# Plain f32 for the projections of a hybrid RWKV-7 / latent-attention block on 8 Trainium2 cores: six raw weight units and one h instead of split fp32r halves

## The chip, the cores and the metric

The kernel runs on all 8 cores of one Trainium2 chip. The time is device microseconds of the slowest core. Each core computes 64 of the 512 output rows; there is no traffic between cores, and each core reads all the weights from HBM.

## What is computed

One layer on x (1, 512, 2048), all in float32 (cut to what matters):

```python
mod = (silu_c @ w_mod[l] + b_mod[l])[:, None, :]          # 6 * 2048 columns
shift_m, scale_m, gate_m, shift_f, scale_f, gate_f = jnp.split(mod, N_MOD, axis=-1)
h = rms_norm(x, g_pre_mix[l]) * (1.0 + scale_m) + shift_m
p = h @ w_in[l]
y_rwkv = rwkv7_mixer(p[..., :RWKV_COLS], ...)             # 16 heads of 64, state recurrence
y_mla = mla_mixer(p[..., RWKV_COLS:], ...)                # latent attention, chunk-causal
o = jnp.concatenate([y_rwkv, y_mla], axis=-1) @ w_out[l]
x = x + gate_m * rms_norm(o, g_post_mix[l])
h = rms_norm(x, g_pre_ffn[l]) * (1.0 + scale_f) + shift_f
o = conv_ffn(h, w_ffn_up[l], conv_w[l], conv_b[l], w_ffn_down[l])
x = x + gate_f * rms_norm(o, g_post_ffn[l])
```

## The kernel before

Three programs follow one another on each core: `stage_mix`, `stage_attention` and `stage_ffn`. Each engine has its own list of instructions, written in Python in the order in which it runs, and semaphores join the lists. There is no scheduler; what stands in a list behind a wait waits too. All weight loads go through SP's queue, in its order.

`stage_mix` has three parts.

*Input stage.* x lies in the tile `z` as 16 blocks of 128 channels by 512 tokens. The modulation is a sum on VectorE: for each of its 96 rows of 128 channels SP loads 1 MB (`load_mod`, three buffers) and `sum_mod` (L750) multiplies it by silu(c) and sums it. For block n the rows 2n and 2n+1 give shift and scale; GpSimd scales z by 1/rms, ScalarE's `made` applies gain and shift into `tmp`, VectorE's `mask` (L756) zeroes the tokens before the sequence's start, and TensorE's `block` (L1043, L1047) multiplies the block with piece n of `w_in` (960 KB, three buffers, `load_piece`) in plain f32: the r, gate and lora columns for the core's own tokens with h as the weights, and five groups of 128 columns for all 512 tokens with the piece as the weights. Besides, ScalarE rounds each block to `h_hi` (fp32r), and VectorE's `low_part` (L760) writes the remainder `h_lo`.

*Products.* The rest of `w_in` comes in 40 units of eight 128x128 tiles (512 KB, tile `w_raw`, two buffers). ScalarE rounds a unit to `w_hi` (`round_unit`, L553), GpSimd subtracts to get `w_lo` (`remainder`, L533), and TensorE's `product` computes each tile's product as three fp32r matmuls, w_hi*h_hi + w_hi*h_lo + w_lo*h_hi, of 512 columns each (L1075; L1071 for the eight units of attention's query part). A stage of four units is `STAGE_PRODUCTS` = 96 such matmuls. The first half stage (`values_ahead`) runs between the input stage and pair 0.

*Pairs.* Eight pairs of heads (`pair(p)`) run the chunked recurrence in many small matmuls of 64x64 tiles (L1006, L1014, L1022, L1030 and others), with copies on ScalarE and masks on VectorE between them. In the gaps TensorE's `fill(gap)` runs the products of the stage that pair p + 2 needs, as many as `SHARE` gives that gap: `fill("start")` behind the pair's first small products, two for each of five levels, then `solve`, `solved`, one for each of seven chain steps, and `end`. The rows of modulation left (eight a pair) are summed by VectorE there. In pair 7 the stage has ten units instead of four, and no next pair is prepared.

`stage_attention` computes the latent attention for the core's tokens. `stage_ffn` multiplies with w_out (16 units of 1 MB through 16 slots, L1735 and L1784), norms, gates and adds (`total` L1767, L1774; root on ScalarE; `residual` on VectorE), turns the rows (L1799, L1806), and runs the feed-forward in 11 groups of eight up units (L1821, L1828) and four down units (L1735). `mod_rows` (L1748) spreads the gates' modulation over the rows by 16 small matmuls: for gate_m behind unit 2, for gate_f behind unit 12, and VectorE multiplies them into `gm` and `gf`. SP refills a slot when the unit in it is `used`.

## Time and profile before

| | |
|---|---|
| median of 3 runs | 1214.52 us (1211.93 to 1216.82) |
| the profiled execution's own time | 1216.71 us |
| its span, slowest core (core 5) | 1214.9 us (others from 1198.5) |
| TensorE busy | 1081.8 us, 89% of the span |
| VectorE busy | 550.1 us, 45% |
| ScalarE busy | 317.3 us, 26% |
| GpSimd busy | 126.6 us, 10% |
| the 40 remainders on GpSimd (L533) | 101.0 us |
| the 40 roundings on ScalarE (L553) | 42.3 us |
| HBM read | 309.79 MB, 256 GB/s over the span |

The span runs from the first to the last instruction of the core. Busy times of different engines overlap. In order of time: input stage to about 196 us, first products to 221 us, eight pairs to 676 us, attention to 766 us, output projection and norms to 834 us, feed-forward to the end. In the rows below L12 is line 12 of the kernel, "[x <-A L34]" is the idle time ahead of an instruction and who ended it, and a plain f32 matmul leaves two records (x10 for five matmuls), an fp32r one leaves one.

### The profile page before, as it was taken

The numbers are of one execution on the slowest core, as the hardware profiler recorded it, in microseconds if no ns is written. First come the engines' busy times: TensorE is split into PE (matmuls) and PEld (weight loads), VectorE is DVE, ScalarE is ACT, GpSimd is POOL, SyncE is SP. The second block draws the span as 40 slices with busy tenths as digits, with TensorE's granted clock in tenths as the row PEclk, the third lists the DMA queues.
The fourth block names the chain that finished last, engine by engine and source line by source line (L and its number), as shares of the span: only waits on it lengthen the run. The fifth ranks groups of instructions, "written<-read, shape, count | busy, mean of one in ns | idle before, by whom it ended". The sixth has DMA issues, their size and how long they took to land. (4 is left out here: it accounts for less than half of the span.)

```text
span 1214.9 us, 24514 instructions; the slowest of 8 cores (1198.5 to 1214.9 us)
## 1 busy us (share of the span) xinstructions
PE 1081.8 (89%) x10990; PEld 592.3 (49%) x10990; DVE 550.1 (45%) x892; ACT 317.3 (26%) x621; POOL 126.6 (10%) x63
## 2 busy tenths in 40 slices
PE   4468778999999999899978798997999999998985
PEld 1133335777787767677756465323333333333322
DVE  6656673787877778587755324012111111111012
ACT  3311113534353434344332223102111111111002
POOL 0311101211211112021243000000000000000000
PEclk9789998999999999899997699997999999999999
DMA  9999994355745555455672592697999999999996
GB/s 287 317 287 342 343 314 173 99 208 187 249 176 197 213 183 194 164 196 188 207 261 90 187 357 105 206 340 276 320 333 344 341 333 344 340 335 343 337 339 229
DMA packets 47657, 312.43 MB, mean 257 GB/s; under 512 B 5312, under 2 KB 5312, under 8 KB 15296
## 3 DMA queue, kind: packets, MB, share of 16 engines
q1 hardware_dynamic: 46688, 308.24, 73.6%
q10 hardware_dynamic: 864, 2.62, 0.7%
q8 instruction: 87, 1.43, 0.5%
q14 instruction: 18, 0.15, 0.0%
HBM read 309.79 MB, written 1.05 MB: 256 GB/s over the span
## 5 line engine op out<-in xcount | busy, mean ns | idle before, releaser
L750 DVE CUSTOM_DVE_ANT_0 work<-work,vec 128x2048 f32<-128x2048 f32 x96 | 245.0, 2559 | 54.5 <-DMA work<-in_w_mod 54.1
L2020 DVE SCALAR_TENSOR_TENSOR ff_gate<-banks,vec,ff_gate 128x64 f32<-128x64 f32 x88 | 24.3, 277 | 316.6 <-ACT ff_val L1927 316.6
L533 POOL TENSOR_TENSOR w_lo<-w_raw,w_hi 128x1024 fp32r<-128x1024 f32 x40 | 101.0, 2528 | 421.1 <-ACT w_hi L553 421.1
L1075 PE MATMUL banks<-h_hi,w_hi 128*128 128x512 f32 x256 | 112.8, 441 | 5.5 <-POOL w_lo L533 3.9
L1075 PE MATMUL banks<-h_hi,w_lo 128*128 128x512 f32 x256 | 110.7, 433 | 0.0
L1075 PE MATMUL banks<-h_lo,w_hi 128*128 128x512 f32 x256 | 105.6, 412 | 0.0
L1821 PE MATMUL banks<-work,ff_h 128*64 128x512 f32 x352 | 87.0, 615 | 2.2 <-DMA work<-in_w_up 1.6
L1043 PE MATMUL banks<-piece,work 128*128 128x512 f32 (+1 forms) x96 | 47.9, 645 | 45.7 <-DVE work L756 45.7
L1047 PE MATMUL banks<-work,piece 128*128 128x512 f32 x160 | 71.7, 595 | 0.0
L1916 ACT ACTIVATE ff_u<-banks 128x512 f32<-128x512 f32 x11 | 6.6, 597 | 249.4 <-PE banks L1828 249.4
L1043 PEld LDWEIGHTS banks<-piece,work 128*128 128x128 f32 x96 | 20.7, 228 | 78.8 <-issue 40.5
L1075 PEld LDWEIGHTS banks<-h_hi,w_hi 128*128 128x128 f32 x256 | 49.2, 192 | 19.5 <-issue 7.3
L1075 PEld LDWEIGHTS banks<-h_lo,w_hi 128*128 128x128 f32 x256 | 49.3, 193 | 13.6 <-issue 3.9
L1075 PEld LDWEIGHTS banks<-h_hi,w_lo 128*128 128x128 f32 x256 | 49.2, 192 | 13.3 <-issue 2.0
L924 DVE COPY_PREDICATED work<-con,banks 128x512 f32<-128x512 int32 x32 | 24.1, 752 | 64.8 <-PE banks L1014 64.8
L1735 PE MATMUL banks<-work,ff_hid 128*64 128x512 f32 x192 | 44.7, 600 | 7.5 <-DMA work<-in_w_down 6.0
L553 ACT ACTIVATE w_hi<-w_raw 128x1024 fp32r<-128x1024 f32 x40 | 42.3, 1057 | 26.9 <-PE banks L1047 13.1
L1821 PE MATMUL banks<-stream_z,ff_h 128*64 128x512 f32 x192 | 46.4, 604 | 2.4 <-DMA stream_z<-in_w_up 2.2
L1828 PE MATMUL banks<-work,ff_h_halo 128*32 128x256 f32 x704 | 48.0, 391 | 0.0
L1047 PEld LDWEIGHTS banks<-work,piece 128*128 128x128 f32 x160 | 30.7, 192 | 31.8 <-issue 30.9
L1821 PEld LDWEIGHTS banks<-work,ff_h 128*64 128x64 f32 x352 | 22.2, 138 | 47.6 <-issue 43.9
L562 ACT ACTIVATE work<-z,mod,gs 128x512 f32<-128x512 f32 x16 | 13.0, 814 | 123.8 <-DVE gs L876 118.7
(306 smaller groups left out, 1604.4 us busy)
## 6 DMA issues: line engine op xcount, KB each, us to landing
work<-in_w_mod SPq DMA_DIRECT2D x96, 1024.0 KB, 7.1
work<-in_w_up SPq DMA_DIRECT2D x44, 1024.0 KB, 19.0
stream_z<-in_w_up SPq DMA_DIRECT2D x24, 1024.0 KB, 26.1
work<-in_w_down SPq DMA_DIRECT2D x24, 1024.0 KB, 28.9
w_raw<-in_w_in SPq DMA_DIRECT2D x40, 512.0 KB, 5.6
piece<-in_pieces SPq DMA_DIRECT2D x16, 960.0 KB, 11.2
stream_late<-in_w_up SPq DMA_DIRECT2D x10, 1024.0 KB, 24.0
stream_spare<-in_w_up SPq DMA_DIRECT2D x10, 1024.0 KB, 24.4
```

Source lines behind the costliest of these rows:

```text
L533: pool.tensor_tensor(m["w_lo"][:, u % 2, :], m["w_raw"][:, u % 2, :], m["w_hi"][:, u % 2, :].bitcast(F32), ALU.subtract).then_inc(s["lo_re ...
L553: act.activation(m["w_hi"][:, u % 2, :], m["w_raw"][:, u % 2, :], ACT.Copy).then_inc(s["hi_ready"], 1)
L562: act.activation(tmp[:, n % 4, :], z[:, n, :], ACT.Identity, scale=m["gs"][:, n:n + 1], bias=m["mod"][:, n:n + 1]).then_inc(s["made"], 1)
L750: dve.tensor_tensor_reduce(buf[:, u % MSLOTS, :], buf[:, u % MSLOTS, :], silu[:], 1.0, vec(m, "b_mod", c), ALU.mult, ALU.add, accum_out=m[ ...
L924: dve.copy_predicated(by_head(TQ[l]), int_masks(f"m{LEVELS[l]}"), of_heads(3, 0)).then_inc(s["t"], 1)
L1043: pe.matmul(bank[3 + j][:, 0:part.stop - part.start], h[:, OWN], w[:, part], start=n == 0, stop=n == KD - 1)
L1047: mm = pe.matmul(b[:], w[:, at_:at_ + P], h, start=n == 0, stop=n == KD - 1)
L1075: mm = pe.matmul(tile[:], w[:, u % 2, i * P:(i + 1) * P], h[:, k_, :], start=k_ == 0 and n % 3 == 0, stop=k_ == KD - 1 and n % 3 == 2)
L1735: mm = pe.matmul(bank[i][HALF[h], :], lhs, stream[SLOT_OF(n)][:, cols(2 * i + h)], start=first, stop=last)
L1821: pe.matmul(bank[b][HALF[h], :], h2[:, k, :], w[:, cols(2 * x + h)], start=k == 0, stop=k == KD - 1)
L1828: mm = pe.matmul(bank[b_halo][quad(j), 0:T // 2], h2_halo[:, k, :], w[:, at_:at_ + T // 2], start=k == 0, stop=k == KD - 1)
L2020: dve.scalar_tensor_tensor(out=tile[:, j, :], in0=tokens(j)[:, b, off:off + CH], scalar=conv(n, w + tap), in1=tile[:, j, :], op0=ALU.mult, ...
```

## The change

All products become plain f32, one matmul a tile, from the raw unit and one masked `h`. So `h_hi`, `h_lo`, `w_hi` and `w_lo`, and ScalarE's, VectorE's and GpSimd's work on them, are gone; `w_raw` gets six buffers, and a unit is loaded when the unit six before it has been used. `UNIT_PRODUCTS` falls from 24 to 8, a stage from 96 to 32 matmuls, and `SHARE` gets new numbers (10, 8, 3, 4, 5, 3, 1 become 2, 3, 1, 1, 2, 1, 0). In the input stage VectorE's mask moves between the two sums of a row pair, `block` reads `h`, ScalarE's `made` waits for the mask of four blocks before, and SP loads the modulation rows ahead of the piece. In `stage_ffn` the rows of gate_f are made behind the first total, into banks 0 and 1, and VectorE multiplies them in behind h2.

```diff
@@ constants and tiles
-UNIT_PRODUCTS = 3 * 8
+UNIT_PRODUCTS = 8
+RAW_SLOTS = 6
-        m["h_hi"], at = mem.put("h_hi", [P, KD, T], F32R, mem.h)
-        m["h_lo"], at = mem.put("h_lo", [P, KD, T], F32R, at)
-        m["w_raw"], at = mem.put("w_raw", [P, 2, UNIT], F32, mem.ring)
-        m["w_hi"], at = mem.put("w_hi", [P, 2, UNIT], F32R, at)
-        m["w_lo"], at = mem.put("w_lo", [P, 2, UNIT], F32R, at)
+        m["h"], _ = mem.put("h", [P, KD, T], F32, mem.h)
+        m["w_raw"], _ = mem.put("w_raw", [P, RAW_SLOTS, UNIT], F32, mem.ring)
-SHARE = {"start": 10, "first": 8, "second": 3, "solve": 4, "solved": 5, "chain": 3, "end": 1}
+SHARE = {"start": 2, "first": 3, "second": 1, "solve": 1, "solved": 2, "chain": 1, "end": 0}
@@ SP
-                if u >= 2:
-                    sp.wait_ge(s["lo_ready"], u - 1)
+                if u >= RAW_SLOTS:
+                    sp.wait_ge(s["unit_used"], u - RAW_SLOTS + 1)
...
@@ ScalarE, GpSimd
-                act.activation(m["w_hi"][:, u % 2, :], m["w_raw"][:, u % 2, :], ACT.Copy).then_inc(s["hi_ready"], 1)
-                pool.tensor_tensor(m["w_lo"][:, u % 2, :], m["w_raw"][:, u % 2, :], m["w_hi"][:, u % 2, :].bitcast(F32),
-                                   ALU.subtract).then_inc(s["lo_ready"], 1)
-                act.activation(m["h_hi"][:, n, :], tmp[:, n % 4, :], ACT.Copy).then_inc(s["hi"], 1)
@@ VectorE, input stage
-                dve.tensor_tensor(tmp[:, n % 4, :], tmp[:, n % 4, :], valid[:], ALU.mult).then_inc(s["masked"], 1)
+                dve.tensor_tensor(m["h"][:, n, :], tmp[:, n % 4, :], valid[:], ALU.mult).then_inc(s["masked"], 1)
-                for u in (2 * n, 2 * n + 1):
-                    sum_mod(u)
+                sum_mod(2 * n)
+                if n >= 1:
+                    mask(n - 1)
+                sum_mod(2 * n + 1)
...
-                if n >= 1:
-                    mask(n - 1)
-                if n >= 2:
-                    low_part(n - 2)
@@ TensorE, products and their counts ahead of pair 0
-                    pe.wait_ge(s["lo_ready"], u + 1)
+                    pe.wait_ge(s[f"raw_loaded{u % RAW_SLOTS}"], 16 * (u // RAW_SLOTS + 1))
-                    k_, i = KD // 2 * half + n // 3, n // 3
-                    mm = pe.matmul(tile[:], w[:, u % 2, i * P:(i + 1) * P], h[:, k_, :],
-                                   start=k_ == 0 and n % 3 == 0, stop=k_ == KD - 1 and n % 3 == 2)
+                    k_ = KD // 2 * half + n
+                    mm = pe.matmul(tile[:], w[:, n * P:(n + 1) * P], h[:, k_, :], start=k_ == 0, stop=k_ == KD - 1)
-            values_ahead(8)
+            values_ahead(3)
...
@@ feed-forward, TensorE
-                if k == 12:
-                    pe.wait_ge(s["gate_m"], NB + 1)
-                    mod_rows(5 * KD, 4)
             total(TOTAL, 0, 2, "sq", "total")
+            pe.wait_ge(s["scaled"], NB)
+            mod_rows(5 * KD, 0)
             total(TOTAL2, 4, 6, "sq2", "total2")
@@ feed-forward, VectorE: the two products move behind h2
-                dve.tensor_tensor(gf[:, cols(i)], bank[4 + i][:], gf[:, cols(i)], ALU.mult).then_inc(s["gate_f"], 1)
+                dve.tensor_tensor(gf[:, cols(i)], bank[i][:], gf[:, cols(i)], ALU.mult).then_inc(s["gate_f"], 1)
```

How the lists move is shown at three places. Line numbers are those of each kernel itself, so that a line of after is 40 to 62 lower than the same one of before.

TensorE in a pair, the first level (L1084 `decay`, L1091 to L1096 `small`, L1014 the first level's products, L1173 the turned values). Before:

```order
L1084 MATMUL banks<-work,z 128x512
L1075 MATMUL banks<-h_hi,w_hi 128x512
L1075 MATMUL banks<-h_lo,w_hi 128x512
L1075 MATMUL banks<-h_hi,w_lo 128x512
...
L1091 MATMUL banks<-con,work 128x128
L1093 MATMUL banks<-work,z 128x66 x2
L1096 MATMUL banks<-con,z 128x2 x4
L1014 MATMUL banks<-z,work 64x64 x16
L1075 MATMUL banks<-h_lo,w_hi 128x512
```

After:

```order
L1022 MATMUL banks<-work,z 128x512
L1014 MATMUL banks<-h,w_raw 128x512 x2
L1029 MATMUL banks<-con,work 128x128
L1031 MATMUL banks<-work,z 128x66 x2
L1034 MATMUL banks<-con,z 128x2 x4
L957 MATMUL banks<-z,work 64x64 x16
L1014 MATMUL banks<-h,w_raw 128x512 x3
```

Ten split matmuls behind `decay` are now two plain ones, and the eight behind the first level's products are three.

SP's queue at the start of the input stage (`load_mod` L466, `load_piece` L459; after L465 and L458). Before:

```order
L466 DMA work<-in_w_mod 128x2048 x3
L459 DMA piece<-in_pieces 128x1920 x3
L466 DMA work<-in_w_mod 128x2048 x5
L459 DMA piece<-in_pieces 128x1920
L466 DMA work<-in_w_mod 128x2048
L498 DMA rotary_tables<-work 128x1024
L466 DMA work<-in_w_mod 128x2048
L459 DMA piece<-in_pieces 128x1920
```

After:

```order
L465 DMA work<-in_w_mod 128x2048 x3
L458 DMA piece<-in_pieces 128x1920 x2
L465 DMA work<-in_w_mod 128x2048 x3
L458 DMA piece<-in_pieces 128x1920
L492 DMA rotary_tables<-work 128x1024
L465 DMA work<-in_w_mod 128x2048 x4
L458 DMA piece<-in_pieces 128x1920
```

Ahead of the fourth piece stood eight modulation rows, and now ten; and the stage ends with two pieces in a row.

TensorE in the feed-forward between the last unit of w_out and the second total. Before:

```order
L1735 MATMUL banks<-stream_spare,y_mla 64x512 x4
L1784 MATMUL banks<-stream_spare,ff_yh 32x512 x4
L1767 MATMUL banks<-ff_stat,con 64x1 x4
L1774 MATMUL banks<-ff_stat,con 32x1 x4
L1767 MATMUL banks<-ff_stat,con 64x1 x4
```

After:

```order
L1673 MATMUL banks<-stream_spare,y_mla 64x512 x4
L1722 MATMUL banks<-stream_spare,ff_yh 32x512 x4
L1705 MATMUL banks<-ff_stat,con 64x1 x4
L1712 MATMUL banks<-ff_stat,con 32x1 x4
L1686 MATMUL banks<-con,mod 64x128 x16
L1705 MATMUL banks<-ff_stat,con 64x1 x4
```

The sixteen matmuls of `mod_rows` now stand between the two totals; before, the same row (L1748) stood behind unit 12 of w_out.

## Rows read from the trace of the kernel before

**Rows 1.** The page, its head.

```profile
span 1214.9 us, 24514 instructions; the slowest of 8 cores (1198.5 to 1214.9 us)
```

**Rows 2.** Windows: us, busy (instructions) of each engine, clock, DMA share, GB/s.

```profile
50.00:70.00 20.00, 18.38 (x42) 8.78 (x43) 14.48 (x18) 4.00 (x6) 4.07 (x3) 0.87 0.76 244
80.00:160.00 80.00, 63.31 (x142) 27.74 (x141) 51.01 (x59) 10.84 (x17) 10.95 (x8) 0.94 1.00 338
175.00:185.00 10.00, 7.15 (x14) 2.83 (x13) 7.97 (x10) 1.96 (x3) 0.00 (x0) 0.83 0.53 191
300.00:400.00 100.00, 98.45 (x1684) 74.62 (x1675) 77.53 (x109) 41.03 (x77) 16.64 (x7) 1.00 0.59 207
700.00:730.00 30.00, 30.00 (x142) 19.25 (x141) 7.61 (x7) 7.99 (x14) 0.00 (x0) 1.00 0.95 348
```

**Rows 3.** TensorE's timeline, starts of pairs: start, us, line, tiles, [idle before].

```profile
220.92 1.63 PE L1022 MATMUL banks<-z 64*64 64x64 f32 x96 [1.88 <-DVE z L735]
...
328.37 1.63 PE L1022 MATMUL banks<-z 64*64 64x64 f32 x96 [0.16 <-issue]
...
381.95 1.63 PE L1022 MATMUL banks<-z 64*64 64x64 f32 x96 [0.16 <-issue]
...
605.76 1.63 PE L1022 MATMUL banks<-z 64*64 64x64 f32 x96 [0.16 <-issue]
...
676.31 1.12 PE L1307 MATMUL banks<-con,work 128*128 128x128 f32 x4 [0.78 <-DVE work L991]
```

**Rows 4.** TensorE's timeline, split products, then plain matmuls of the input stage.

```profile
331.36 0.40 PE L1075 MATMUL banks<-h_lo,w_hi 128*128 128x512 f32 x1
...
333.21 0.40 PE L1075 MATMUL banks<-h_hi,w_hi 128*128 128x512 f32 x1
...
55.65 4.46 PE L1047 MATMUL banks<-work,piece 128*128 128x512 f32 x10
59.94 1.02 PE L1043 MATMUL banks<-piece,work 128*128 128x512 f32 x2
```

**Rows 5.** TensorE's waits, 219 to 680 us: total us, times, longest.

```profile
PE banks L1213 <- issue: 4.9, 1, 4.9
PE banks L1075 <- POOL w_lo L533: 3.9, 1, 3.9
PE banks L1071 <- POOL w_lo L533: 3.5, 4, 0.9
PE banks L1286 <- ACT work L710: 2.2, 1, 2.2
```

**Rows 6.** Windows in pair 7.

```profile
630.00:656.00 26.00, 20.25 (x311) 15.51 (x310) 11.60 (x14) 6.37 (x10) 6.75 (x2) 0.87 0.47 178
656.00:676.00 20.00, 17.83 (x107) 10.56 (x107) 9.47 (x6) 4.56 (x12) 8.73 (x3) 0.50 0.09 27
```

**Rows 7.** Timelines of VectorE and TensorE, last blocks, first product.

```profile
180.62 0.68 DVE L756 TENSOR_TENSOR work<-work 128x512 f32<-128x512 f32 x1
...
181.36 4.11 PE L1043 MATMUL banks<-piece,work 128*128 128x512 f32 x6 [2.85 <-DVE work L756]
...
189.60 2.31 PE L1043 MATMUL banks<-piece,work 128*128 128x512 f32 x6
191.75 4.46 PE L1047 MATMUL banks<-work,piece 128*128 128x512 f32 x10
...
200.91 0.76 PE L1075 MATMUL banks<-h_hi,w_hi 128*128 128x512 f32 x1 [1.56 <-DVE z L735]
```

**Rows 8.** Gate rows, gap before the second total, its window, VectorE's gate products.

```profile
810.06 1.97 PE L1748 MATMUL banks<-con,mod 128*64 128x128 f32 x32
...
826.41 0.59 PE L1767 MATMUL banks<-ff_stat,con 128*64 128x1 f32 x8 [3.74 <-ACT ff_squares L1889]
...
820.00:838.00 18.00, 11.08 (x88) 7.33 (x80) 7.17 (x20) 8.18 (x23) 0.00 (x0) 0.59 0.73 305
...
821.33 1.29 DVE L1975 TENSOR_TENSOR ff_tmp<-banks,ff_gate_m 128x512 f32<-128x512 f32 x2 [7.97 <-ACT ff_squares L1889]
```

More of the change, by code:

```diff
@@ L486, in _ @@
                 load_mod(u)
-            for n in range(BSLOTS):
+            for n in range(2):
                 load_piece(n)
-            for n in range(KD):
-                for u in (2 * n + MSLOTS, 2 * n + 1 + MSLOTS):
+            for u in range(MSLOTS, 6):
+                load_mod(u)
+            load_piece(2)
+            sp.wait_ge(s["sin_out"], 2)
+            sp.dma_start(d["tables"], tables[:]).then_inc(s["kept"], 16)
+            for u in range(6, 8):
+                load_mod(u)
+            for n in range(BSLOTS, KD):
+                for u in (2 * n + 2, 2 * n + 3):
                     if u < 2 * KD:
                         load_mod(u)
-                    if u % 2 and BSLOTS <= n + 1 < KD:
-                        load_piece(n + 1)
-                if n == 2:
-                    sp.wait_ge(s["sin_out"], 2)
-                    sp.dma_start(d["tables"], tables[:]).then_inc(s["kept"], 16)
+                load_piece(n)
             for j in range(2, 4):
@@ L644, in _ @@
                 identity(dst, "eye_kept")
-            for j in range(2):
-                round_unit(stage_unit(2, j))
             def pair(p):
@@ L699, in pair @@
                 act.activation(TU[:, 0:4, :], four(b_t[:]), ACT.Copy).then_inc(s["tu_a"], 1)
-                if not ahead:
-                    round_unit(stage_unit(LAST_STAGE, 7))
                 for c in range(NCH - 1):
@@ L710, in pair @@
                     act.activation(S[:, c + 1, :], src, ACT.Copy, scale=dCs[:, p % 2, c:c + 1]).then_inc(s["st"], 1)
-                    if ahead and c == 2:
-                        round_unit(stage_unit(p + 3, 0))
-                    if not ahead and c in (1, 3):
-                        round_unit(stage_unit(LAST_STAGE, 8 + c // 2))
                 act.wait_ge(s["yp"], p + 1)
@@ L1031, in to_channels @@
                 return mm
-            def split(part):
-                return ((m["w_hi"], m["h_hi"]), (m["w_hi"], m["h_lo"]), (m["w_lo"], m["h_hi"]))[part]
             def block(n):
@@ L1040, in block @@
                 pe.wait_ge(s[f"piece_loaded{slot}"], 16 * (n // BSLOTS + 1))
-                w, h = m["piece"][:, slot, :], tmp[:, n % 4, :]
+                w, h = m["piece"][:, slot, :], m["h"][:, n, :]
                 for j, part in enumerate(OWN_PARTS):
@@ L2009, in _ @@
                                       m["mod"][:, SHIFT + c:SHIFT + c + 1], ALU.mult, ALU.add).then_inc(s["h2"], 1)
+            dve.wait_ge(s["rows"], 3)
+            for i in range(NB):
+                dve.tensor_tensor(gf[:, cols(i)], bank[i][:], gf[:, cols(i)], ALU.mult).then_inc(s["gate_f"], 1)
             def convolve(g):
```

78 lines of the change are left out of this document (21 added, 57 removed).

## The prediction

> **What bounds the kernel now.** I read the page first, then the windows, then TensorE's timeline and waits, and last the ends of the two stages that the change also touches. The page gives a span of 1214.9 us [rows 1]; the run itself took 1216.71 us, 2.2 us above the median of 1214.52. The windows split it. Up to about 181 us the input stage runs against the load queue: 338 GB/s and DMA share 1.00 from 80 to 160 us, but only 0.76 from 50 to 70 us, so some 4.8 us of transfer time go unused there, and the last bytes of the stage land some 5.3 us after 175 us [rows 2]. In the pairs DMA is at 0.59, VectorE at 78 of 100 us, TensorE at 98 and the clock at 1.00. Pair 2 takes 53.58 us from its first triple of small products at L1022 to the next pair's [rows 3]. So TensorE's list sets the pairs, and of that list 96 matmuls a pair are the split products at L1075 (in pair 7, 48 of them at L1071). Attention and the feed-forward behind them are untouched but for the gate rows, and shift as a whole.
>
> **Pairs 0 to 6: +37.0 us.** A product of one 128x128 weight tile with 512 columns is three fp32r matmuls before the change. Eight of them stand between starts of 331.36 and 333.21 us: 0.231 us each, 0.694 us for the three [rows 4]. Plain f32 of the same shape is in the trace too: the ten records of L1047 (each of its five matmuls leaves two) take 59.94 - 55.65 = 4.29 us, 0.858 us for one matmul, at full clock and back to back [rows 4]. So a product gets dearer by 0.165 us. A pair has 32 of them: +5.28 us, and seven pairs +37.0 us. The small matmuls around them don't change, and each gap still holds a fill. The gap that gets smaller most, the one ahead of a pair's first masks (ten matmuls, 2.3 us, become two, 1.7 us), loses 0.6 us; the last fill of a pair (one matmul) is gone, but TensorE must wait there for ScalarE's copies of y, so I count nothing for it. The 40 roundings on ScalarE, 40 remainders on GpSimd and 16 low parts on VectorE cost nothing today, since TensorE's list covers them everywhere but in pair 7 and the input stage; the cover stays. The weight units come from the same queue, six ahead instead of two, so no transfer of pairs 0 to 6 is later than now.
>
> The bounds of that price are 0 (if the gaps hide it, a rival below) and 4 x 0.231 = 0.925 us for a product, were plain f32 four single reads; I take the L1047 rows, since they are the same shape, tile and clock. The Trainium skill says in "FP8 and Floating Point Precision", TensorE Precision Notes, that true FP32 is four passes through the array, where reduced FP32 is one truncated read. By that rule a product costs 0.925 us, and the whole change would come out 0.067 x 272, some 18 us, slower than my sum. The rows give 3.7 reads and not 4, so I keep 0.858. For the clock: 30 us of dense plain f32 from 700 to 730 us ran at a granted 1.00, which is 2.4 GHz [rows 2], so I expect no loss there.
>
> **Pair 7: -15.3 us.** It takes 676.31 - 605.76 = 70.5 us [rows 3] although it prepares no next pair. Two things stretch it. TensorE waits 3.9 and 3.5 us for remainders on GpSimd and 2.2 us for ScalarE's copy of the state, which sits behind roundings that wait for units: 9.6 us [rows 5]. And the idle engine loses its clock: 0.87 from 630 to 656 and 0.50 from 656 to 676 us, where it was busy for 17.8 us [rows 6]; half of that is 8.9 us, and the stretch before adds some 2. That leaves 49.9 us of work, and its 32 plain products add 5.28: 55.2 us. All three waits go with the rounding. Late next is unit 37, the third last: it is issued behind the last modulation row, after VectorE's fifth sum of the pair, and TensorE wants it at the second step of the chain. I get it landing within about 1 us of its use, so a wait of 0 to 2 us there. Bounds: -9.6 (the waits alone) plus 5.3, and -20.6 plus 5.3; I take the far end, because a clock that isn't lost needs no recovery.
>
> **Input stage: -8.9 us.** Two moves. VectorE's mask of block n-1 now stands between the two sums of row n instead of behind both, and modulation rows are loaded a block earlier against the pieces. In the trace of before, mask 14 starts at 180.62 us, behind the last sum, so block 14 starts at 181.36 with a slow clock, block 15 at 189.60; its first part takes 2.15 and its last 4.29 us, so it ends at 196.0 [rows 7]. After the change the masks of both are ready by about 175 us and the last two loads are pieces 14 and 15. At the start, block 0 begins some 9 us earlier and the wait for its slot no longer holds up the rows behind it in SP's queue, so the 4.8 us of 50 to 70 us are used: last landing 181 - 4.8 = 176.2 us, piece 14 at 960 KB over 338 GB/s = 2.9 us before, 173.3. Two blocks of 6.44 us and some start-up: 187.1 instead of 196.0. Bounds: -4 (only VectorE's order helps) and -14 (a clock that never falls and an earlier piece).
>
> **Between the blocks and pair 0: +3.2 us.** Pair 0 starts 24.9 us after the last block, after a chain through TensorE, ScalarE and VectorE, with a TensorE wait of only 1.88 us at its end [rows 3]. In it stand 16 value products, now 13.7 instead of 11.1 us. The first ones start at 200.91 us after an idle stretch [rows 7], at the half clock, where the plain ones cost double too: three of them 5.1 us, where eight fp32r took 3.5. The keys' norms and the spread behind them so come 2 to 3.2 us later, and VectorE's last 6.4 us with them. The rounding unit ahead of `own` on ScalarE is gone, but the products wait for VectorE's keys there, so that gives nothing. Bounds 0 and +5.
>
> **Gate rows: -4.5 us.** The 16 small matmuls of L1748 at 810.06 us (1.97 us [rows 8]) leave the output projection, which is TensorE-bound, and go to where TensorE idles for 3.74 us before the second total. They wait there for VectorE's two products of the gate with the bank (done at 822.6 us), and queued behind them is only the second total, whose squares are ready at 826.4: no cost, -2.0 us. VectorE's two gate products move behind h2, in idle time, and the first down projection finds them done. Besides, from 820 to 838 us the clock is at 0.59, with TensorE busy for 11.1 of 18 us [rows 8]: about 15 us at 1.2 GHz, worth up to 4.5 us. More work in the gap may keep it up; bounds 0 and -4.5, I take -2.5. Both count in full, since DMA stands still until the first up unit frees a slot.
>
> **Sum.** +37.0 - 15.3 - 8.9 + 3.2 - 4.5 = +11.5 us. Against the profiled 1216.7 that is 1228.2, against the median **1226 us**. With the terms' bounds combined, not all at one end, this case runs from 1219 to 1233. The waits "for issue" inside the pairs (the longest 4.9 us [rows 5]), of which the profile shows no cause, are kept as they are. What a measurement of this kernel can tell from no change is about 0.5%, 6 us.
>
> **Rivals.**
> *A. The gives-back are fuller.* Input stage at its -14 end, clock kept in the feed-forward, fewer issue waits since TensorE's list gets a third shorter in its large records. For: each bound has a row. Against: they have to come together. Some 9 us less: 1217 us. Chance 0.18.
> *B. The gaps of the pairs are set by the handshakes, not by the products, and swallow the dearer ones.* One mechanism: each fill stands between a small matmul group and VectorE's or ScalarE's answer to it; if a gap has at least 0.3 us to spare that the records hide, +37.0 and pair 7's 5.3 vanish and the time is 1226 - 42 = 1184, with half of it hidden 1205; it decides from about 40% hidden on. For: the ends of matmuls are modelled, so a busy TensorE doesn't prove that it works. The Trainium skill says so in "Trainium Kernel Development and Optimization", Performance Expectations: matmul busy time is a bad measure of distance from the limit, because matmuls are pipelined. Against: the starts inside a fill are an even 0.231 us apart [rows 4], and the long list of TensorE's waits has none for VectorE or ScalarE in pairs 0 to 6 but the 1.88 us ahead of pair 0: the three for GpSimd and ScalarE in it [rows 5] are those of pair 7. Chance 0.06; I put it at 1190.
> *C. Pair 7 keeps its waits.* Its units come behind modulation rows in SP's queue, and those wait for VectorE; if units 36 to 39 land 3 us late each, the wait takes the place of the remainder's and the clock falls again. For: the order of the queue is unchanged. Against: the steps of rounding and remainder between landing and use are gone, and six units fit. +15: 1241 us. Chance 0.09.
> *D. A product costs four reads, 0.925 us, in these gaps.* +18: 1244 us. For: the products stand between small matmuls, not back to back as at L1047. Against: the fp32r products stand in the same gaps, and keep their even step there [rows 4]. Chance 0.05.
> The forecast itself has 0.62.
>
> **Range and chances.** The forecast case holds 1219 to 1233; A reaches down to 1212 and half of C to 1240. Low 1212, high 1240. Slower than 1220.6: nearly all of the forecast (0.57), C and D (0.14), a little of A (0.03): 0.74. Within 0.5%: 0.19. Faster than 1208.4: B and a piece of A, 0.07.
>
> **What would show it.** A pair should take 58.9 us, with two records a product, 0.43 us apart, and TensorE still at 98%. Pair 7 should be 54 to 57 us with a clock of 1.00. The last block should end near 187 us and DMA be at 1.00 from 50 to 70 us; pair 0 should start near 215 us; the first up unit comes 10 to 12 us later than now. The forecast is wrong if a pair stays within 2 us of 53.6 (B), if pair 7 is over 65 us (C), if a product takes 0.92 us (D), or if the input stage ends before 183 or after 192 us.

## The result and the profile after

| | |
|---|---|
| the changed kernel | 1236.38 us median of 4 runs (1232.06 to 1238.52) |
| the kernel before, same chip | 1214.52 us median of 3 runs (1211.93 to 1216.82) |
| ratio of after to before | 1.0161, 95% interval 1.0131 to 1.019 |
| forecast | 1226 us, 1212 to 1240 |
| the profiled execution's own time | 1236.63 us, span 1234.8 us (core 6; others from 1218.8) |

(In some executions the cores of one die, whatever the kernel, show a lower granted clock and the time is longer; such runs, here one of the kernel before (1264.8 us) and nine among those of the experiments (1231.5 to 1339.19 us), are left out of all medians, ratios and comparisons.)

The kernel is slower by 1.6%, between 1.3 and 1.9: some 20 us where 11.5 were forecast. The head of the page, and two groups of it:

```profile
span 1234.8 us, 23806 instructions; the slowest of 8 cores (1218.8 to 1234.8 us)
...
PE 1130.4 (92%) x10718; PEld 539.1 (44%) x10718; DVE 505.5 (41%) x876; ACT 269.2 (22%) x565; POOL 30.3 (2%) x23
...
L1014 PE MATMUL banks<-h,w_raw 128*128 128x512 f32 x512 | 264.0, 632 | 5.3 <-DVE z L688 2.7
L703 DVE CUSTOM_DVE_ANT_0 work<-work,vec 128x2048 f32<-128x2048 f32 x96 | 225.8, 2358 | 47.6 <-DMA work<-in_w_mod 47.6
```

GpSimd fell from 126.6 to 30.3 us and ScalarE from 317.3 to 269.2: the remainders and roundings are gone. TensorE, which sets the time, rose from 1081.8 to 1130.4 us. The 512 records of L1014 are 256 plain f32 products, two records each. (L1014, and L1011 for the query part, are now the products, L965 is the start of a pair, L983 and L987 are the block; line numbers are 40 to 62 lower than before.)

The page is one core's. The start of each stage was read from TensorE's timeline on all eight cores, and this table (worked out from it) has the means, in us:

| stretch | before | after | difference | forecast |
|---|---|---|---|---|
| start to the last block's end | 194.3 | 186.9 | -7.4 | -8.9 |
| last block's end to pair 0 | 24.8 | 27.9 | +3.1 | +3.2 |
| pairs 0 to 6 | 382.3 | 423.9 | +41.6 | +37.0 |
| pair 7 | 68.4 | 54.3 | -14.1 | -15.3 |
| attention | 90.4 | 89.5 | -0.9 | 0 |
| output projection | 51.4 | 49.2 | -2.2 | -2.0 |
| its end to the first up unit | 13.9 | 13.9 | 0.0 | -2.5 |
| feed-forward to the end | 382.5 | 382.5 | 0.0 | 0 |
| sum | 1207.9 | 1228.1 | +20.2 | +11.5 |

**The pairs.** Core 5 again, the core of the rows of before: two pair starts next to each other, a fill of three products, and the start and end of pair 7 (TensorE's timeline):

```profile
334.48 1.63 PE L965 MATMUL banks<-z 64*64 64x64 f32 x96 [0.59 <-ACT work L673]
...
349.59 2.84 PE L1014 MATMUL banks<-h,w_raw 128*128 128x512 f32 x6
...
394.79 1.63 PE L965 MATMUL banks<-z 64*64 64x64 f32 x96 [0.59 <-ACT work L673]
...
635.03 1.63 PE L965 MATMUL banks<-z 64*64 64x64 f32 x96 [0.59 <-ACT work L673]
...
689.36 0.66 PE L1245 MATMUL banks<-con,work 128*128 128x128 f32 x4
```

Pair 2 runs from 334.48 to 394.79, 60.3 us, against 53.58 [rows 3]. The shortest pairs take 59.02 us, on every core: +5.45 a pair where +5.28 was forecast. Six records of a fill last 2.84 us to the modelled end of the last; the step between products is 0.858 us (measured below). Ahead of each pair there is now a wait of 0.59 us for ScalarE's copies of y, where it was 0.16 [rows 3]. The windows of an undisturbed pair on core 5, before and after:

```profile
328.37:381.95 53.58, 52.97 (x907) 40.15 (x908) 41.82 (x58) 22.25 (x42) 9.52 (x4) 1.00 0.58 202
```

```profile
394.79:453.80 59.01, 58.00 (x875) 34.21 (x876) 37.43 (x58) 18.34 (x38) 0.00 (x0) 1.00 0.50 181
```

TensorE's busy time went from 52.97 to 58.00 us, and the longer wait is the rest. The last fill, now gone and counted at nothing, may have covered some of that wait; no run tests it.

Pair 7 runs from 635.03 to 689.36, 54.33 us, the same on every core; no wait for a unit is in it.

The windows of core 5 (us, busy and instructions of PE, PEld, DVE, ACT, POOL, then clock, DMA share, GB/s):

```profile
50.00:70.00 20.00, 17.57 (x42) 7.46 (x40) 16.04 (x17) 2.45 (x3) 6.43 (x4) 0.99 1.00 319
80.00:160.00 80.00, 64.56 (x144) 28.29 (x143) 46.59 (x52) 7.35 (x9) 8.85 (x7) 0.94 1.00 340
300.00:400.00 100.00, 96.69 (x1470) 56.72 (x1469) 63.06 (x97) 29.59 (x63) 0.00 (x0) 1.00 0.57 193
656.00:690.00 34.00, 33.55 (x470) 18.68 (x461) 15.55 (x19) 7.58 (x18) 0.00 (x0) 1.00 0.45 157
831.00:849.00 18.00, 12.85 (x120) 9.01 (x120) 8.37 (x22) 8.21 (x23) 0.00 (x0) 0.72 0.91 337
```

From 50 to 70 us DMA went from 0.76 to 1.00 [rows 2]. Pair 7 has a clock of 1.00 where it had 0.50 [rows 6]. The gap behind the output projection is at 0.72 instead of 0.59 [rows 8], and is no shorter for it.

**The input stage's end.** Last blocks of core 5, VectorE's masks and TensorE's block:

```profile
173.58 2.39 PE L983 MATMUL banks<-piece,h 128*128 128x512 f32 x6 [2.13 <-DMA piece<-in_pieces]
173.91 0.69 DVE L709 TENSOR_TENSOR h<-work 128x512 f32<-128x512 f32 x1 [0.89 <-ACT work L545]
...
180.10 2.31 PE L983 MATMUL banks<-piece,h 128*128 128x512 f32 x6
182.24 4.46 PE L987 MATMUL banks<-h,piece 128*128 128x512 f32 x10
```

The last mask is ready at 174.6 us (173.91 + 0.69), and block 14 starts on the landing of its piece, as forecast, at 173.58. The end is 186.7 us on this core, 9.5 earlier than its 196.2; over the cores 7.4.

**The gate rows.** TensorE's timeline of core 5 behind the output projection:

```profile
832.53 0.40 PE L1705 MATMUL banks<-ff_stat,con 128*64 128x1 f32 x8 [1.39 <-ACT ff_squares L1828]
833.11 0.24 PE L1712 MATMUL banks<-ff_stat,con 128*32 128x1 f32 x8 [0.18 <-ACT ff_squares L1828]
833.35 1.97 PE L1686 MATMUL banks<-con,mod 128*64 128x128 f32 x32
837.09 0.40 PE L1705 MATMUL banks<-ff_stat,con 128*64 128x1 f32 x8 [1.77 <-ACT ff_squares L1828]
...
845.02 3.68 PE L1758 MATMUL banks<-work,ff_h 128*64 128x512 f32 x8 [0.54 <-DVE ff_h L1943]
```

The 16 matmuls (L1686) stand where TensorE used to idle for 3.74 us [rows 8], and 1.77 us of idle time are left, ended by ScalarE's squares. The first up matmuls still take 3.68 us at half clock.

**Waits for issue.** This is the largest miss of the sum. A pair that nothing disturbs takes 53.57 us before and 59.02 after. Seven of them make 375.0 and 413.1 us, so 7.3 us of the 382.3 and 10.8 of the 423.9 are something else. TensorE's timeline of core 3 in pair 1, its worst:

```profile
275.01 1.02 PE L1014 MATMUL banks<-h,w_raw 128*128 128x512 f32 x2
279.09 1.12 PE L1014 MATMUL banks<-h,w_raw 128*128 128x512 f32 x2 [3.06 <-issue]
...
283.09 5.10 PE L1014 MATMUL banks<-h,w_raw 128*128 128x512 f32 x6
```

TensorE stands still for 3.06 us with no semaphore to wait for. Behind it three products take 5.10 us to the modelled end instead of 2.84: the clock is at half until about 288 us. The two together make that pair 65.6 us long. The window before the stall, and, from the list of DMA queues for the half microsecond from 276.5 to 277 us, the queue of instructions (packets, MB, share of 16 engines):

```profile
266.00:277.00 11.00, 9.31 (x174) 4.98 (x170) 7.40 (x15) 2.54 (x7) 0.00 (x0) 1.00 0.99 347
```

```profile
q8 instruction: 1, 0.02, 11.6%
```

For 11 us the queue of weight loads runs at a DMA share of 0.99. At 276.7 us, as that burst ends, one packet of 16 KB of instructions is transferred. The packet before it on that queue had come 18.5 us earlier; the median distance is 8 us. TensorE goes on 1.4 us after the packet's end. All 18 waits for issue of more than 1 us in the pairs of the eight cores end 1.2 to 1.6 us after the end of such a packet, and so do the 13 of the kernel before. The DMA share in the 11 us ahead of the packet is 0.91 to 0.99 in the 18 cases, and 0.61 to 0.88 in the 13 of before. That is a coincidence in time so far; two experiments below make it a cause in the changed kernel. For the kernel before, the last experiment leaves it open.

### The profile page after: what moved, and what is told of

It reads as the page before. It is cut to its first block and busy times, and to the rows that moved or that the text cites. A ratio compares the mean times of both kernels' runs of the same rounds, so it can differ in the third digit from the quotient of the medians.

```text
span 1234.8 us, 23806 instructions; the slowest of 8 cores (1218.8 to 1234.8 us)
## 1 busy us (share of the span) xinstructions
PE 1130.4 (92%) x10718; PEld 539.1 (44%) x10718; DVE 505.5 (41%) x876; ACT 269.2 (22%) x565; POOL 30.3 (2%) x23
## 5 line engine op out<-in xcount | busy, mean ns | idle before, releaser
L1014 PE MATMUL banks<-h,w_raw 128*128 128x512 f32 x512 | 264.0, 632 | 5.3 <-DVE z L688 2.7
L703 DVE CUSTOM_DVE_ANT_0 work<-work,vec 128x2048 f32<-128x2048 f32 x96 | 225.8, 2358 | 47.6 <-DMA work<-in_w_mod 47.6
L1014 PEld LDWEIGHTS banks<-h,w_raw 128*128 128x128 f32 x512 | 88.6, 193 | 78.8 <-issue 71.7
L987 PE MATMUL banks<-h,piece 128*128 128x512 f32 x160 | 84.7, 684 | 0.0
L983 PE MATMUL banks<-piece,h 128*128 128x512 f32 (+1 forms) x96 | 48.2, 649 | 24.7 <-DMA piece<-in_pieces 13.7
L987 PEld LDWEIGHTS banks<-h,piece 128*128 128x128 f32 x160 | 35.2, 220 | 38.9 <-issue 37.5
L983 PEld LDWEIGHTS banks<-piece,h 128*128 128x128 f32 x96 | 20.5, 227 | 59.7 <-issue 56.4
L1758 PEld LDWEIGHTS banks<-work,ff_h 128*64 128x64 f32 x352 | 22.2, 138 | 49.2 <-issue 43.2
L957 PEld LDWEIGHTS banks<-z,work 64*64 64x64 f32 x1536 | 27.7, 136 | 25.7 <-issue 25.6
L973 PEld LDWEIGHTS banks<-work 64*64 64x64 f32 x576 | 20.2, 133 | 42.5 <-issue 42.5
L1765 PEld LDWEIGHTS banks<-work,ff_h_halo 128*32 128x32 f32 x704 | 18.5, 110 | 44.3 <-issue 36.9
L957 PE MATMUL banks<-z,work 64*64 64x64 f32 x1536 | 34.4, 226 | 0.4 <-issue 0.2
```

Of the source, the lines that this page charges most:

```text
L703: dve.tensor_tensor_reduce(buf[:, u % MSLOTS, :], buf[:, u % MSLOTS, :], silu[:], 1.0, vec(m, "b_mod", c), ALU.mult, ALU.add, accum_out=m[ ...
L957: mm = pe.matmul(banks[g][o, j:j + CH], lhsT[i, n, :], rhs[i, n, :], start=True, stop=True)
L973: mm = pe.matmul(out[HALF[g]], lhsT[h, n, :], rhs(h, n), start=start, stop=stop)
L983: pe.matmul(bank[3 + j][:, 0:part.stop - part.start], h[:, OWN], w[:, part], start=n == 0, stop=n == KD - 1)
L987: mm = pe.matmul(b[:], w[:, at_:at_ + P], h, start=n == 0, stop=n == KD - 1)
L1014: mm = pe.matmul(tile[:], w[:, n * P:(n + 1) * P], h[:, k_, :], start=k_ == 0, stop=k_ == KD - 1)
```

## The experiments

Chips differ: on those of the experiments the kernel before took 1220 to 1228 us. Stages are therefore compared with a control on the same chip where there is one, in means over the eight cores.

### The kernel before again: the control

> The kernel before once more, as the control for the profiles of this call on the same chip. Input stage to 194 to 196.5 us, pairs 0 to 6 380 to 385 us, pair 7 67 to 70 us (means of the cores). All theories expect the same.

Measured: 1219.97 us; last block at 196.1, pairs 0 to 6 381.6, pair 7 68.1 us, as expected. Input stages end about 2 us later on this chip than in the first profile. The kernel with one read of the products (below), which has the same input stage, gives 196.1 on another chip too.

### The input stage's moves alone

```diff
-                for u in (2 * n, 2 * n + 1):
-                    sum_mod(u)
+                sum_mod(2 * n)
+                if n >= 1:
+                    mask(n - 1)
+                sum_mod(2 * n + 1)
...
-            for n in range(BSLOTS):
+            for n in range(2):
                 load_piece(n)
```

(with the new order of the loads, as in the change; splits, roundings and remainders stay)

> The kernel before with the input stage's two moves alone (mask of the block before between the two sums, modulation rows loaded ahead of the pieces); roundings, remainders and products as before. Theory: the 7.4 us that the last block's end gained in the change come from these two moves, not from the absent roundings and remainders, so the last block ends at 187 us (mean of the cores; 194.3 before) and all behind it shifts by -7 us with nothing else changed. Rival: GpSimd and the remainders' absence gave it (VectorE's sums are 0.2 us shorter each without GpSimd), then the end stays above 191 us.

Measured: the last block ends at 189.9 us (mean of the cores); the same stage without these moves, in the run with one read below, on the same chip, ended at 196.1. That lies between the 187 of the theory and the 191 of the rival, but both took their numbers from another chip. The block's last rows on core 5 of the two:

```profile
185.49 4.46 PE L1049 MATMUL banks<-work,piece 128*128 128x512 f32 x10
```

```profile
193.16 4.45 PE L1047 MATMUL banks<-work,piece 128*128 128x512 f32 x10
```

That is -6.2 us in the mean with all roundings and remainders in place, and the changed kernel's own input stage on that chip (the run without row loads, below) ends at 189.9 as well. So the two moves are the whole gain here. The rest was not better: 1220.94 us beside one run of 1227.79 of the kernel before, with pairs 0 to 6 at 385.2 us.

### One read of each product

```diff
-UNIT_PRODUCTS = 3 * 8
+UNIT_PRODUCTS = 8
...
-                w, h = split(n % 3)
+                w, h = m["w_hi"], m["h_hi"]
```

(w_hi*h_lo and w_lo*h_hi are left out, so the products lose precision; the shares of the gaps are as in the change)

> The kernel before with one fp32r read of each product (w_hi*h_hi); w_hi*h_lo and w_lo*h_hi are left out, all roundings, remainders and loads stay. 64 of a pair's 96 large matmuls go, 14.8 us at 0.231 us each. If TensorE's list sets the pairs down to there: 38.8 us for pairs 0 to 6, some 1108 us in all. Rival, VectorE is close behind: it is busy for 78 % of a pair (41.8 us), so a pair stops at 42 to 46 us, with waits of TensorE for VectorE in it.

Measured: 1170.79 us. Pairs took 45.6 to 56.8 us, 48.9 in the mean, and not 38.8: the rival's side, and beyond it. The window 300 to 400 us of core 5 and a row of its waits in the pairs:

```profile
300.00:400.00 100.00, 88.81 (x1716) 67.28 (x1714) 84.38 (x116) 44.83 (x84) 19.92 (x9) 0.86 0.68 231
```

```profile
PE banks L1014 <- DVE work L924: 10.1, 7, 1.5
```

TensorE now waits for VectorE's masks, and its clock is lower (0.86), which takes back part of what the shorter list gives. Leaving two of three large matmuls out is worth 5.7 us a pair in the mean (a seventh of 382.3 is 54.6, less 48.9), not 14.8. So the split kernel's pairs are not far above the point where other engines set the time. This run says nothing of what is added to TensorE's list; the next one does.

### Every product twice

```diff
+                    if twice:
+                        pe.matmul(tile[:], w[:, n * P:(n + 1) * P], h[:, k_, :], start=k_ == 0, stop=False)
-                    mm = pe.matmul(tile[:], w[:, n * P:(n + 1) * P], h[:, k_, :], start=k_ == 0, stop=k_ == KD - 1)
+                    mm = pe.matmul(tile[:], w[:, n * P:(n + 1) * P], h[:, k_, :], start=k_ == 0 and not twice, stop=k_ == KD - 1)
```

(the sums come out double)

> The changed kernel with each 128x128 by 512 product of the pairs issued twice (sums come out double; the query part not doubled). If the pairs are bound by TensorE's list and a plain f32 product costs 0.858 us in the gaps as well: 59.0 + 32 * 0.858 = 86.5 us for pairs 0 to 6, and pair 7 54.3 + 13.7 = 68.0. If the handshakes had hidden part of the price (rival B of the prediction), the second copy costs more than the first did: then the first's slope of 5.46 / 32 over three reads must differ from the second's. The stalls: if they come at places of the program (instruction memory), their number a pair stays while the time between them grows.

Measured: 1434.13 us. Starts of pairs 1 and 2 on core 5:

```profile
300.69 1.52 PE L965 MATMUL banks<-z 64*64 64x64 f32 x89 [0.59 <-ACT work L673]
...
387.17 1.63 PE L965 MATMUL banks<-z 64*64 64x64 f32 x96 [0.58 <-ACT work L673]
```

86.48 us here; 52 of the 56 distances on the eight cores lie within 0.1 us of 86.49. (86.49 - 59.02) / 32 = 0.858 us for a product, what ten records of the input stage had given [rows 4]. So the gaps hide no part of the price of what is added to the changed kernel. And no wait for issue of over 1 us is left in pairs 0 to 6: the same program places are passed, but each pair's loads are spread over 86 us (DMA share 0.32 instead of 0.57). In pair 7, where 68.0 us were expected, four cores took 68.2 to 68.5; three others, at 71.6, and one, at 69.4, had one such wait of 1.3 to 1.8 us each, behind 11 us at a DMA share of 0.71 to 0.91.

### No modulation rows loaded in the pairs

```diff
                 for n, u in enumerate(mods):
-                    load_mod(u)
```

(VectorE sums what is in its buffers, without waiting for a landing: the gates' modulation is left out)

> The changed kernel without the loads of the modulation rows in the pairs (8 MB of about 10.5 MB a pair); VectorE sums stale buffers, so gates come out wrong. TensorE's list is unchanged. Theory: the waits of 1 to 3 us of TensorE for issue inside pairs, each followed by a stretch at the half clock, are a fetch of its instructions that stands behind these transfers; then they go, pairs 0 to 6 take 7 * 59.0 = 413 to 416 us instead of 424 (mean of the cores), and the run comes out near 1226. Rival: they come from elsewhere (the engine's own sequencer, other traffic), then the pairs still take 420 us or more.

Measured: 1229.39 us, pairs 0 to 6 413.4 us in the mean (413.1 to 413.8), against 7 * 59.02 = 413.1. The window of core 5:

```profile
300.00:400.00 100.00, 97.92 (x1472) 56.99 (x1471) 64.31 (x99) 29.56 (x63) 0.00 (x0) 1.00 0.15 44
```

TensorE's list is the same, its instructions are fetched as often (51 packets between 215 and 650 us against 50), and no wait for issue of over 1 us is left. The rival is out: the waits need the transfers. This does not tell whether their share or their line does it.

### Two raw slots

```diff
-RAW_SLOTS = 6
+RAW_SLOTS = 2
```

> The changed kernel with two raw slots instead of six. It tells what gave pair 7 its 14 us. Theory: the absent rounding and remainder did, and a unit's load (512 KB) fits into the time of the unit before it but for the query units (two products, 1.7 us each): pair 7 takes 54.3 to 60 us and pairs 0 to 6 stay at 59.02 undisturbed. Rival: the six slots did, then pair 7 is at 65 us or more, with waits for units and the clock at the half level again.

Measured: 1291.62 us. The theory falls, in the pairs as much as in pair 7: pairs 0 to 6 take 60 to 73 us each, 65.1 in the mean, and pair 7 65.3. From the waits of core 1, TensorE's in the pairs, then VectorE's from 215 to 720 us:

```profile
PE banks L957 <- DVE work L867: 20.5, 13, 2.7
```

```profile
DVE work L703 <- DMA work<-in_w_mod: 101.2, 24, 8.4
```

and TensorE's timeline in its pair 7:

```profile
686.05 2.08 PE L1011 MATMUL banks<-w_raw,h 128*128 128x512 f32 x2 [4.45 <-DMA w_raw<-in_w_in]
...
697.47 1.14 PE L1014 MATMUL banks<-h,w_raw 128*128 128x512 f32 x2 [2.10 <-DMA w_raw<-in_w_in]
```

With two slots a unit's load waits in SP's queue for a release by TensorE, and the modulation rows queued behind it wait as well. VectorE waits 101 us for rows in the pairs, its masks come late, and TensorE waits 20.5 us for them. So pair 7's 14 us need the absent rounding and the six slots together: without the slots 3 us of them are left (68.4 to 65.3), and every other pair costs another 6 us. In the split kernel a unit leaves its raw slot once the remainder is made, not when its products are done; that this is why two slots are enough there is argued from its list and not tested.

### Both sets of moves without plain f32

```diff
+            pe.wait_ge(s["scaled"], NB)
+            mod_rows(5 * KD, 0)
             total(TOTAL2, 4, 6, "sq2", "total2")
```

(with the rest of the gate rows' move and the input stage's)

> The kernel before with the change's two sets of moves and without its plain f32: input stage (mask between the sums, modulation rows ahead) and gate rows behind the first total. Theory: -6.5 us at the last block's end, -2 us in the output projection, nothing in the gap behind it: ratio to before 0.993, some 8.5 us faster. Rival: the loss of GpSimd's remainders was needed for either, then 0.997 or more.

Measured: 1217.47 us, beside 1219.97 of the control; a second run took 1221.55. By stages against the control: last block -6.0, output projection -1.5, the gap behind it -0.1 us, as the theory has it. But pairs 0 to 6 took 2.2 us more, pair 7 0.8 and the feed-forward 2.6 more (388.3 against 385.7), so 2.5 us (against the control) to 3.7 (the two runs against the median of seven of the kernel before) were left of 8.5. That is a ratio of 0.997, where the theory had 0.993 and the rival 0.997 or more: the stages that were moved gained as the theory has it, so the rival's reason isn't borne out, but the program as a whole gained what the rival had said. The feed-forward's large products are the same in all these kernels and took between 382.5 and 388.3 us in the means of the profiles. Why it gave back part of the earlier start here isn't settled.

### A mixed version

```diff
+                mm = pe.matmul(b_v[:], h_own[:, k_, :], w[:, n * T:(n + 1) * T], start=k_ == 0, stop=k_ == KD - 1)
...
+                    dve.tensor_tensor(h_own, m["h_hi"][:, :, OWN].bitcast(F32), m["h_lo"][:, :, OWN].bitcast(F32),
+                                      ALU.add).then_inc(s["h_own"], 1)
```

(pair 7 alone: the query part in plain f32; SHARE for it 6, 6, 2, 2, 2, 2, 0; q units in the raw slot 1, in z's blocks 6 and 7 and in the places of hi and lo of slot 1)

> A version built from the findings: split fp32r products as before for the 32 products of each of pairs 0 to 6, the input stage's and the gate rows' moves, and in pair 7 the query part's 16 products in plain f32 from raw units (three more places for units, one h of the core's own columns added up by VectorE), so that only two of its ten units are rounded. Theory: input stage -6.5, output projection -2, pair 7 at 54.3 - 16 * 0.165 = 51.7 us (-16.7), pairs 0 to 6 as before: some 25 us faster, ratio 0.979. Rival: the handshakes of pair 7 are no longer covered by its smaller gaps (six fp32r products, 1.4 us, where there were eight) or by VectorE's extra sum, then pair 7 stays at 58 us or more and the ratio is above 0.985.

Measured: ratio 0.9888 (0.9817 to 0.9959), half of what was expected and on the rival's side (above 0.985). Three things took the rest. Pairs 0 to 6 took 387.2 us in the mean against 381.6 of the control; part of that is in pairs 4 and 5, where most waits for issue stand (115.7 against 113.3 us for the two), part in the long pair 0 below. In pair 7, 54.3 to 61.8 us long (57.2 in the mean), TensorE's row of core 2:

```profile
634.47 1.13 PE L1057 MATMUL banks<-z,work 64*64 64x64 f32 x32 [6.12 <-ACT z L703]
```

ScalarE's rounding of unit 35, which waits for the unit's load, stands ahead of the copies of a level, and TensorE needs the copies. And on cores 4 and 5 the last block was late (193.0 us), pair 0 started at 224.0 and 223.3 us instead of 214.0 to 216.2, and took 62.1 and 63.0 us instead of 53.6. The window of core 5 over its pair 0:

```profile
223.00:286.00 63.00, 62.20 (x907) 47.70 (x907) 41.79 (x58) 21.33 (x40) 7.09 (x3) 0.78 0.45 143
```

TensorE is busy throughout, and the clock is at 0.78.

### The changed kernel again, and with its rows paced

```diff
                 for n, u in enumerate(mods):
+                    sp.wait_ge(s[f"mod_landed{(u - 1) % MSLOTS}"], 16 * ((u - 1) // MSLOTS + 1))
                     load_mod(u)
```

> The changed kernel once more, as the control for e8_paced on the same chip: pairs 0 to 6 421 to 426 us (8 to 13 us above 7 * 59.02), pair 7 54.3 us. All theories expect the same.

> The changed kernel; in the pairs SP waits for the landing of one modulation row before it issues the next, so that no more than one row and one or two units (4.5 to 6 us of transfer) are queued at a time, where up to three rows and three units stand in line now (11 us at full rate ahead of each wait for issue). The bytes are the same. Theory: the 16 KB fetches of TensorE's instructions stand behind that line; with a short line they come in time, the waits for issue of over 1 us in the pairs go, and pairs 0 to 6 take 413 to 416 us: 8 to 10 us less than the control. Rival 1: it is the share of transfers and not their line that delays a fetch, then the waits stay and the pairs take 420 us or more. Rival 2: rows now come too late for VectorE, then the undisturbed pair is longer than 59.03.

Measured: the control took 1243.23 us, its pairs 0 to 6 423.2 us. Paced, they took 413.4 us, 0.2 above the undisturbed seven, with the same bytes. No wait for issue of over 1 us is left in them on any core. The window of core 3 that had held the burst:

```profile
266.00:277.00 11.00, 10.08 (x111) 4.94 (x114) 8.47 (x10) 2.35 (x8) 0.00 (x0) 1.00 0.65 229
```

From 220 to 630 us the DMA share of that core is 0.50 in the control and here; in the 11 us of the burst it was 0.99 in the first profile and is now 0.65. So in the changed kernel it is the long line at full share ahead of the fetch that makes it late, and neither the bytes nor the program's place. The ratio to before is 1.0074 (1.0048 to 1.0101) where the changed kernel alone had 1.0161. More could have come of it, as the other cores ended at 1221 to 1228 us and core 4 at 1233: on cores 4 and 7 pair 7 took 63.5 and 62.1 us instead of 54.3. Core 4, a row of its timeline and a window:

```profile
675.91 1.12 PE L1012 MATMUL banks<-w_raw,h 128*128 128x512 f32 x2 [2.08 <-DMA w_raw<-in_w_in]
```

```profile
680.00:695.00 15.00, 14.73 (x85) 6.93 (x84) 0.71 (x3) 1.54 (x6) 0.00 (x0) 0.50 0.00 1
```

The pacing makes the last units late, TensorE waits 2.08 us for one, and then runs the remaining products at half clock: 15 us at 0.50. This is rival C of the prediction, at 8 to 9 us where 15 were put, and here it is the pacing that brings it about.

### The mixed version, paced

```diff
-                    units = [0, 1, 2]
+                    units = [0, 1, 2, 5]
...
+                    sp.wait_ge(s[f"mod_landed{(u - 1) % MSLOTS}"], 16 * ((u - 1) // MSLOTS + 1))
```

> e6_mixed with the same wait between modulation rows, and with the load of unit 35 ahead of units 33 and 34 in SP's queue, so that ScalarE's rounding of it, which held up the copies of level 2 by 1.5 to 6.1 us, finds it landed. Theory: pairs 0 to 6 at 7 * 53.58 + 1 to 3 = 376 to 378 us (387 in e6_mixed, 382 in the kernel before on that chip), pair 7 at 52 to 54 us (57.2 in e6_mixed), all else as e6_mixed: 25 to 30 us faster than before, ratio 0.976 to 0.98, where no core runs its input stage at 0.81. Rival: the split pairs need the loads where they are (two raw slots), then pairs get longer than 53.6 undisturbed.

Measured: 1195.21 us median, ratio 0.9768 (0.9736 to 0.98), 28 us faster than before, and 48 us below the changed kernel's run on the same chip. Pairs 0 to 6 take 380.0 us where 376 to 378 were expected. The waits for issue in pair 4 are gone, but in pair 5 every core still has one of 2.4 to 4.3 us. On core 5:

```profile
488.12 0.34 PE L1288 MATMUL banks<-work,z 64*64 64x2 f32 x7 [4.04 <-issue]
```

It stands at this same line on all eight cores, and the kernel before has one there on all eight cores too (L1213, up to 5.41 us), its control on seven. It also begins again 1.3 to 1.6 us after a packet of instructions, but the DMA share in the 11 us ahead is only 0.66 to 0.80, and pacing didn't remove it. So for this wait the line of loads isn't shown to be the cause; its place in the program is a rival that no run here rules out.

Pair 7 takes 52.3 us on four cores (52 to 54 expected), 55 to 60 on the others. Pair 7 of core 5:

```profile
595.00:647.00 52.00, 50.64 (x839) 33.34 (x842) 30.62 (x40) 11.92 (x25) 3.36 (x1) 1.00 0.62 211
```

No core had a long pair 0. This version beats both kernels.

## Why the prediction was right, and where it was not

The direction held, and the time came out near the upper end of the range, 10 us above the number. It lies above the 1219 to 1233 us of the forecast case itself. It is in the stated range because that was widened to 1240 for half of rival C, units late in pair 7, and C didn't happen. So that the range holds the result is in part luck. Step by step:

*The bound.* That TensorE's list sets the changed kernel's pairs, and that rival B's hidden price was not there, is shown by the doubled products: 0.858 us for each one added, to the third digit.

*Pairs, forecast +37.0, measured +41.6.* The price of a product, taken from the L1047 rows, was right; 0.925 us, four reads, is ruled out by the same run. Of the other 4.6 us, 1.2 are the undisturbed pair's +5.45 instead of +5.28: the wait for ScalarE at the pair's end, counted at nothing, grew from 0.16 to 0.59 us, while TensorE's busy time grew by 5.03 us and not 5.28. Whether those 0.25 us are the thinner gap ahead of the masks isn't shown. The step that failed is the sentence that the waits for issue "are kept as they are". They were read as a fixed cost of unknown cause. In the changed kernel they are late instruction fetches, made late by the line of weight loads, and the mean excess in seven pairs was 10.8 us instead of 7.3. The fetches were in the trace of before, 13 of 13 times, though what makes those of its pair 5 late is open. Whether the excess grew because of the six slots isn't shown: the split kernel with the input stage's moves alone had 10.2 on its chip, with both moves 8.8, and without them the kernel before had 6.6 and 7.3.

*Pair 7, forecast -15.3, measured -14.1.* The waits went and the clock was at 1.00, as forecast; on core 5, from which the term was read, it was -16.2 (70.55 to 54.33), and the mean is smaller because the pair took 68.4 us in the mean before. The reading that it was the absent rounding was incomplete. With two slots plain f32 has none of the gain. The wait of 0 to 2 us for unit 37 didn't come.

*Input stage, forecast -8.9, measured -7.4.* The mechanism held in full on the core that it was read from (-9.5). In the mean it was less, mainly because core 5 was among the latest before (196.2 against a mean of 194.3); of the rest, the two cores that ran at a clock of 0.81 after are a part (189.1 and 187.7 us, against 186.4 in the mean of the six others). The experiment shows that the moves alone give it.

*Between blocks and pair 0: +3.1 for +3.2. Output projection: -2.2 for -2.0.* Right; the second also without plain f32 (-1.5).

*Gate rows' gap, forecast -2.5, measured 0.0.* The step that failed is that a clock kept up shortens this gap. The granted clock did rise, from 0.59 to 0.72 over 18 us, but the gap stayed 13.9 us in both kernels, and in the split kernel with the move: it is a chain of squares, root and products on ScalarE and VectorE, and the large matmuls behind it start at half clock as ever (3.68 us for the first eight, row above).

*Attention, forecast 0, measured -0.9.* In the profiles it takes 88.2 to 92.1 us on single cores, in all kernels. In the two of this comparison it goes with the stage's mean granted clock: 88.2 to 88.7 us at 0.96, 89.0 to 90.0 at 0.925 to 0.943, 91.4 to 92.0 at 0.906 to 0.925, and the changed kernel has four cores at 0.96 where the kernel before has none. What decides the clock there isn't known.

Together 4.6 + 2.5 + 1.5 + 1.2 = 9.8 us in one direction and 0.9 + 0.2 + 0.1 in the other: that is what separates +20.2 from +11.5, but for rounding.

## What to carry to other kernels

When TensorE's list sets a stage, a dearer matmul is paid in full, and what a change gives back elsewhere must be added up against count times price; here plain f32 with its six slots paid only in pair 7, where the rounding held units up, and the moves, which need no plain f32, gave back 6.0 and 1.5 us in their own stages. A wait "for issue" behind a stretch of DMA share near 1.00 deserves a look at the instruction queue's packets before it is called fixed: in the changed kernel, waiting for one large load's landing before the next is issued freed 10 us at half the DMA's capacity, though it must not make a late load later. In the split kernel one such wait per core stayed. And a wait costs more than its length where the clock goes to half behind it: 3.06 us cost 6.6, 2.08 us cost 9.2, while one of 1.5 us without it cost 1.6.

## What the runs showed of the hardware

- **TensorE's instructions come over the same DMA engines in packets of 16 KB**, about every 8 us in these pairs, and TensorE starts 1.2 to 1.6 us after the late packet's end. On each core of the changed kernel two or three of them in the pairs held TensorE up by over 1 us, up to 3.1 us, behind 11 us at a DMA share of 0.91 to 0.99. The Trainium skill has each engine take turns between the queues it has work for, a packet at a time ("DMA: Bandwidth & Descriptors", Queues, rings and completion order). By that rule alone a 16 KB packet would pass the line at once, and the bursts wouldn't matter. The trace doesn't show when a fetch is asked for, but with the line shortened and the bytes kept the waits of this kernel went, so turns between queues didn't protect it here. The split kernels have such waits of up to 5.4 us at mostly lower shares (0.61 to 0.92), and the one in pair 5 outlived the pacing.
- **A granted clock of 0.81** on two cores of eight, from the input stage into pair 0, in the changed kernel (6 and 7, 66 to 225 us), with two slots (6 and 7) and in the first mixed version (4 and 5), both 135 to 294 us:

```profile
80.00:160.00 80.00, 71.18 (x142) 30.31 (x141) 46.26 (x52) 7.32 (x9) 8.86 (x7) 0.81 1.00 340
```

  That is core 6 of the changed kernel; core 5 beside it is at 0.94 in the same window. It lies between the two levels, 1.2 and 2.4 GHz. Pair 0 started some 5 us later on these two cores (219.2 and 217.8 us against 211.9 to 216.3), and in the mixed version pair 0 itself became 9 us longer. The Trainium skill describes such a level, 13/16, taken by a whole die when several of its cores compute densely ("TensorE: Matmul & The Clock Gate", Part 1: The HAM clock gate). The level agrees (0.81), the whole die doesn't: cores 4 and 5 share theirs with 6 and 7 and kept 0.96 and 0.94. It appeared only in kernels with the input stage's moves, in 3 of 10 profiles of such; no run settles what sets it off.
- **A product of 128x128 with 512 columns in plain f32 takes 0.858 us at full clock**, 3.7 times an fp32r read (0.231 us), measured by adding 32 a pair.
